# Norms and gated unit between the products of an input projection, and a four-tile-deep first norm

### What does this kernel compute?

```python
x = layer_norm(x, ln_in_g, ln_in_b)                  # 1024 tokens x 1024
cols = x @ w_in[l]                                   # 18 feature tiles of 128, and 396 columns wanted by token
(a_val, a_gate, b_cols, c_u, c_v, ...) = jnp.split(cols, in_points, axis=-1)
out_a = conv_mixer(a_val, a_gate, ...)               # silu(group_norm(conv31(val * sigmoid(gate))))
out_b, v_first = rwkv7_mixer(b_cols, ...)            # token shift, normalised keys, recurrence over chunks
out_c = gmlp_mixer(c_u, c_v, ...)                    # gelu(u) * (tril(w_s) @ layer_norm(gelu(v)) + b_s)
out_d = nsa_mixer(...)                               # three kinds of attention
mix = jnp.concatenate([out_a, out_b, out_c, out_d], axis=-1) @ w_out[l]
x = layer_norm(ALPHA * x + mix, ...)                 # then memory attention and the experts
```

### Which lines change?

The first norm gets eight buffers: all input tiles are loaded at once, the tile after next is transposed while the next is measured, and ScalarE does the centring and scaling that VectorE did. The first two half tiles of the projection are cut into four pieces between the last transposes. The order of the output tiles becomes convolution first, then the 396 token-major columns, made with the tokens stationary and the weights moving (192 products of 396 columns in the eight PSUM banks, no transposes back), then the rest. The group norm, the gated unit and the keys' sums go between the products of the last eight tiles; the block of its own is gone, and so is the half norm at the start of the recurrence. (`GroupNorm.means` is split in `means` and `variances`; its bodies are the same.)

```diff
...
+    ORDER = (0, 4, 9, 10, 1, 5, 6, 7, 2, 3, 8)
+    BY_TOKEN = 2
+    AFTER = BY_TOKEN + 2
     with ExitStack() as ctx:
-        xin, xln, gb = actT[:, 0:2, :], actT[:, 2:4, :], actT[:, 4:6, :]
-        staged = xin
+        xin, xln, gb = head, rest, actT[:, 4:6, :]
...
+                sp.dma_start(xin[:, t, :], A["x"][t]).then_inc(x_in[t], 16)
+                if t == 4:
...
+            for i in range(1, NWT // 2):
                 for j in range(2):
                     sp.wait_ge(w_split, 2 * i + (j - 1))
-                    sp.dma_start(w_raw[:, j, :, :], A["w_t"][bass.ds(2 * i + j, 1), :, :].rearrange(
-                        "o p (k c) -> p (o k) c", k=KT)).then_inc(w_in[j], 16)
+                    if BY_TOKEN <= i < AFTER:
+                        k = 2 * (2 * (i - BY_TOKEN) + j)
+                        sp.dma_start(w_raw[:, j, :, :].rearrange("p (m k) c -> p m (k c)", m=NBACK),
+                                     A["w_t"][NPT:NWT, :, k * P:(k + 2) * P].rearrange("m p x -> p m x")).then_inc(w_in[j], 16)
+                    else:
+                        sp.dma_start(w_raw[:, j, :, :], A["w_t"][2 * ORDER[i] + j].rearrange("p (k c) -> p k c", k=KT)).then_inc(w_in[j], 16)
+                if i == 1:
+                    sp.wait_ge(ln_done, TT)
+                    for n, (to, name) in enumerate(((wsT, "gmlp_wT"), (gm_gb, "gmlp_ln"), (bs, "gmlp_bs"))):
+                        sp.dma_start(to, A[name]).then_inc(gm_in[n], 16)
+                    sp.dma_start(conv_gn, A["conv_gn"]).then_inc(conv_gn_in, 16)
...
+            def measure(t):
+                st = stat[:, t % 2, :]
+                dve.wait_ge(x_in[t], 16)
+                for n in range(2):
+                    link(nc.vector.bn_stats(st[:, 6 * n:6 * n + 6], xin[:, t, n * HALF:(n + 1) * HALF]))
+                nc.vector.bn_aggr(st[:, 12:14], st[:, 0:12]).then_inc(var_ready, 1)
+            def shift_of(t):
+                st = stat[:, t % 2, :]
+                dve.wait_ge(std_ready, t + 1)
+                link(nc.vector.reciprocal(st[:, 15:16], st[:, 14:15]))
+                nc.vector.tensor_scalar(st[:, 12:13], st[:, 12:13], st[:, 15:16], -1.0, ALU.mult, ALU.mult).then_inc(shift, 1)
+            measure(0)
             for t in range(TT):
-                j = t % 2
-                dve.wait_ge(x_in[j], 16 * (t // 2) + 16)
-                normalise(nc, dve, link, xin[:, j, :], stat[:, j, :], gb[:, 0, :], var_ready, std_ready, t + 1, normed)
-                if t:
-                    rest_of_x(t - 1)
-            rest_of_x(TT - 1)
+                if t + 1 < TT:
+                    measure(t + 1)
+                shift_of(t)
+                if t >= 2:
+                    rest_of_x(t - 2)
+                if t == 0:
+                    dve.wait_ge(gb_in, 16)
+                dve.wait_ge(centred, t + 1)
+                nc.vector.tensor_tensor(xin[:, t, :], xin[:, t, :], gb[:, 0, :], ALU.mult).then_inc(normed, 1)
+            for t in range(TT - 2, TT):
+                rest_of_x(t)
...
+            dve.sem_inc(conv_done, 1)
...
+                if n == 6:
+                    measure_values()
                 for j in range(2):
-                    dve.wait_ge(proj_kept[j], at // 2 + 1)
+                    dve.wait_ge(proj_kept[j], ORDER.index(at // 2) + 1)
...
+            normalise_values()
+            norm.centre(dve, link)
+            for n in range(4):
...
+            mix()
...
+            def centre(t):
+                st = stat[:, t % 2, :]
+                act.wait_ge(shift, t + 1)
+                nc.scalar.activation(xin[:, t, :], xin[:, t, :], ACT.Identity, scale=st[:, 15:16], bias=st[:, 12:13]).then_inc(centred, 1)
+            root(0)
+            for t in range(TT):
+                if t >= 2:
+                    keep(t - 2)
+                if t + 1 < TT:
+                    root(t + 1)
+                centre(t)
+                if t in (2, 3):
+                    act.wait_ge(w_in[t - 2], 16)
+                    nc.scalar.copy(w_hi[:, t - 2], w_raw[:, t - 2]).then_inc(w_rounded, 1)
+            for t in range(TT - 2, TT):
+                keep(t)
+            def evacuate(i, js=range(2)):
+                for j in js:
+                    n = 2 * ORDER[i] + j
+                    dst = head[:, n, :] if n < NHEAD else rest[:, n - NHEAD, :]
+                    act.wait_ge(proj_done[j], i + 1)
+                    nc.scalar.copy(dst, ps[:, 2 * j:2 * j + 2, :].rearrange("p b n -> p (b n)")).then_inc(proj_kept[j], 1)
...
+            for n in range(TT):
+                t = (n + 4) % TT
+                if n < TT - 1:
+                    act.wait_ge(nat_done, n + 1)
+                else:
+                    act.wait_ge(proj_done[1], AFTER)
+                last = nc.scalar.copy(nat[:, t, :], ps[:, n, 0:NNAT])
+                if n in (1, 3):
+                    last.then_inc(proj_kept[n // 2], 2)
+            last.then_inc(nat_kept, 1)
+            act.wait_ge(nat_kept, 1)
+            v = nat[:, :, 0:256]
+            nc.scalar.activation(v, v, ACT.Gelu_apprx_tanh).then_inc(gelu_v, 1)
+            for i in range(AFTER, AFTER + 4):
+                evacuate(i)
+            act.wait_ge(v_var, TT)
+            nc.scalar.activation(mv[:, :, 2], mv[:, :, 1], ACT.Sqrt, bias=M.ln_eps).then_inc(v_std, 1)
             act.wait_ge(shifted, 1)
             nc.scalar.activation(rest[0:HD, RW_LORA, :], rest[0:HD, RW_LORA, :], ACT.Tanh)
             nc.scalar.activation(rest[:, RW_GD, :], rest[:, RW_GD, :], ACT.Sigmoid)
+            evacuate(AFTER + 4)
+            for j in range(2):
+                act.wait_ge(proj_kept[j], AFTER + 5)
+            u = head[:, GM_U:GM_U + 2, :]
+            nc.scalar.activation(u, u, ACT.Gelu_apprx_tanh).then_inc(gelu_u, 1)
+            norm.roots(act)
+            evacuate(AFTER + 5, range(1))
             act.wait_ge(kk_sum, 1)
             nc.scalar.activation(kk_tmp, ps[:, 4:8, :].rearrange("p (c b) n -> p c (b n)", c=2), ACT.Sqrt,
                                  scale=float(HD)).then_inc(kk_norm, 1)
-            for m in range(NBACK):
-                keep_back(m)
-                if m + 2 < NBACK:
-                    stage_tile(m + 2)
-            for j in range(2):
-                act.wait_ge(x0_out[j], 16 * (TT // 2))
+            evacuate(AFTER + 5, range(1, 2))
+            act.wait_ge(conv_gn_in, 16)
+            for n, part in enumerate(norm.parts):
+                act.wait_ge(conv_normed, n + 1)
+                nc.scalar.activation(part, part, ACT.Silu, scale=conv_gn[:, n // 2, 0:1], bias=conv_gn[:, n // 2, 1:2])
+            evacuate(AFTER + 6)
...
+                if t >= TT // 2:
+                    j, part = (t - TT // 2) // 2, t % 2
+                    if part == 0:
+                        pe.wait_ge(x_split, TT // 2)
                         pe.wait_ge(w_split, j + 1)
-                        project(j, 0)
...
+            def by_token(i, j):
+                n = 2 * (i - BY_TOKEN) + j
+                pe.wait_ge(w_split, 2 * i + (j + 1))
+                parts = [w[:, j].rearrange("p (k m) c -> p k (m c)", m=NBACK) for w in (w_hi, w_lo)]
+                for at in range(TT):
+                    bank = (at + 4) % TT if n == 0 else at
+                    t = (bank + 4) % TT
+                    if n == 0 and bank in (0, 2):
+                        pe.wait_ge(proj_kept[bank // 2], BY_TOKEN)
+                    for k in range(2):
+                        for z, (left, right) in enumerate(((x_hi, 0), (x_hi, 1), (x_lo, 0))):
+                            mm = nc.tensor.matmul(ps[:, bank, 0:NNAT], left[:, 2 * n + k, t * P:(t + 1) * P],
+                                                  parts[right][:, k, 0:NNAT], start=n == k == z == 0, stop=n == 3 and k == 1 and z == 2)
+                    if n == 3 and at < TT - 1:
+                        mm.then_inc(nat_done, 1)
+                mm.then_inc(proj_done[j], 1)
+            for j in range(2):
+                project_tile(1, j)
+            for i in range(BY_TOKEN, AFTER):
+                for j in range(2):
+                    by_token(i, j)
+            with pe.Fori(AFTER, AFTER + 4) as i:
                 for j in range(2):
                     project_tile(i, j)
-            def turn_back(m):
-                j = m % 2
-                pe.wait_ge(proj_kept[j], NPT // 2 + m // 2 + 1)
-                if m < 2:
-                    pe.wait_ge(kk_norm, 1)
-                else:
-                    pe.wait_ge(nat_kept, m - 1)
+            pe.wait_ge(conv_done, 1)
+            pe.wait_ge(nat_kept, 1)
+            norm.means(pe, M.mean64)
+            for j in range(2):
+                project_tile(AFTER + 4, j)
+            norm.variances(pe, M.mean64)
+            project_tile(AFTER + 5, 0)
+            pe.wait_ge(kk_sq, 1)
+            pe.wait_ge(norm.std_ready, 4)
+            for n in range(4):
```

(136 more changed lines are left out.)

169 lines of the change are left out of this document (31 added, 138 removed).

### What does the profiler show before the change?

One profiled execution on the slowest core, in us unless ns is written; L12 is line 12 of the kernel. 1 busy time (PEld: TensorE's weight loads), 2 busy tenths in 40 slices (PEclk: granted clock), 3 DMA queues, 4 the chain that ended last, 5 costly groups with the idle time before them and its releaser, 6 DMA issues. The chain is left out here.

```text
span 1902.2 us, 25656 instructions
## 1 busy us (share of the span) xinstructions
PE 1606.8 (84%) x10061; PEld 1213.8 (64%) x10062; DVE 960.6 (51%) x1434; ACT 549.5 (29%) x800; POOL 308.6 (16%) x239
## 2 busy tenths in 40 slices
PE   2799995778999549983995999999739999999987
PEld 2688873455665238981783765678527777777753
DVE  6202998534432775547440220145364748555857
ACT  2111001322233331112110211121134647554753
POOL 3233430420000020002225400002200000000011
PEclk9899997879999779997997999999859999999999
DMA  5211110300000000002225710112237758857885
GB/s 179 90 44 44 54 35 0 123 0 1 1 1 1 27 1 3 3 3 91 98 78 193 265 66 13 53 55 89 83 159 289 291 216 310 330 194 313 336 323 213
DMA packets 39851, 221.93 MB, mean 117 GB/s; under 512 B 6753, under 2 KB 7521, under 8 KB 31201
## 3 DMA queue, kind: packets, MB, share of 16 engines
q1 hardware_dynamic: 23216, 162.44, 22.7%
q0 software_dynamic: 9648, 33.75, 5.0%
q10 hardware_dynamic: 6912, 24.68, 3.2%
HBM read 183.10 MB, written 37.75 MB: 116 GB/s over the span
## 5 line engine op out<-in xcount | busy, mean ns | idle before, releaser
L2127 PE MATMUL ps<-ex_w_hi,ex_x_hi 128*128 128x512 f32 x352 | 140.3, 399 | 4.3 <-DVE ex_x_lo L2071 4.3
L296 PE MATMUL ps<-x_hi,w_hi 128*128 128x512 f32 x352 | 141.3, 401 | 2.4 <-DVE x_lo L169 2.4
L296 PE MATMUL ps<-x_lo,w_hi 128*128 128x512 f32 x352 | 140.2, 398 | 0.0
L2127 PE MATMUL ps<-ex_w_lo,ex_x_hi 128*128 128x512 f32 x352 | 140.1, 398 | 0.0
L296 PE MATMUL ps<-x_hi,w_lo 128*128 128x512 f32 x352 | 140.1, 398 | 0.0
L2127 PE MATMUL ps<-ex_w_hi,ex_x_lo 128*128 128x512 f32 x352 | 139.9, 398 | 0.0
L1711 PE MATMUL ps<-actT,xa_wq 128*128 128x512 f32 x256 | 110.5, 592 | 0.0
L73 POOL TENSOR_TENSOR o_y<-o_z,o_gb 128x1024 f32<-128x1024 f32 x16 | 48.3, 3022 | 371.7 <-DVE o_z L67 371.7
L192 DVE SCALAR_TENSOR_TENSOR head<-actT,conv_w,head 128x1024 f32<-128x1024 f32 x60 | 99.7, 1702 | 1.1
L1649 DVE COPY xa_qT<-ps 128x1024 f32<-128x1024 f32 x4 | 4.9, 1225 | 167.2 <-PE ps L1711 167.2
L1711 PEld LDWEIGHTS ps<-actT,xa_wq 128*128 128x128 f32 x256 | 48.6, 190 | 59.5 <-issue 59.3
(11 more groups left out here) (441 smaller groups left out, 3586.6 us busy)
## 6 DMA issues: line engine op xcount, KB each, us to landing
w_gate<-in_moe_wg SPq DMA_DIRECT2D x16, 2048.0 KB, 8.2
w_up<-in_moe_wu SPq DMA_DIRECT2D x16, 2048.0 KB, 10.9
w_down<-in_moe_wd SPq DMA_DIRECT2D x16, 2048.0 KB, 12.6
y_dram<-ex_y ACTq DMA_DIRECT2D x23, 512.0 KB, 10.9
w_raw<-in_w_t SPq DMA_DIRECT2D x22, 512.0 KB, 3.6
y_dram<-xa_zero_row POOLq DMA_DIRECT2D x17, 512.0 KB, 12.6
o_res<-x_dram SPq DMA_DIRECT2D x16, 512.0 KB, 3.3
x_dram<-o_y ACTq DMA_DIRECT2D x16, 512.0 KB, 2.9
```

The costliest lines, as they stand in the source:

```text
L296: mm = nc.tensor.matmul(ps[:, 2 * j + n, :], left[:, j, k, :], right[:, k, half], start=k == x == 0, stop=k == KT - 1 and x == 2)
L2127: mm = nc.tensor.matmul(ps[:, bank, :], left[:, k, :], right, start=k == z == 0, stop=k == KT - 1 and z == 2)
```

### What were the times without the change?

| what | value |
|---|---|
| profiled execution | 1904.13 us, span 1902.2 us, mean granted clock 0.928 |
| busy: PE, DVE, ACT, POOL | 1606.8, 960.6, 549.5, 308.6 us |
| PE in 100 to 150 us, 150 to 200 us | busy all of it, granted clock 1.00 |
| evacuations of output tiles (ACT L246) | at 106.45, 117.61, 128.77 us |
| the 31 taps (DVE L190, L192) | 179.94 to about 282.2 us |
| last evacuation of a staged tile before the keys' sums | 284.84 us |
| group norm's products (PE L868, L871) | 5.22 and 3.73 us |
| the gated unit's mixing products (PE L968) | 5.53 us |
| reciprocal for the keys (DVE L217) | 12.96 us |
| first instruction of VectorE in the attention stage | 343.18 us |

### What happened to the run time?

Change in run time: -3.9%.

The changed kernel took 1828.69 us (median of four, 1825.24 to 1833.39) against 1903.1 us (1900.47 to 1906.93) for the kernel before: ratio 0.9609, 95% interval 0.9577 to 0.9642, so 74.4 us less. The profiled execution took 1825.27 us, its span is 1823.5 us, 78.7 us less than the span before. The four executions of the changed kernel fall into two pairs: 1825.24 and 1825.27 us at a mean granted clock of 0.943, 1832.11 and 1833.39 us at 0.938 and 0.937. The profiled one is of the shorter pair, which is why the profiles differ by 78.7 us and the medians by 74.4.

What follows compares the result with a forecast made beforehand. Bounds: the first norm's chain, then TensorE's product stream up to the attention; afterwards the gated unit's block and VectorE's work. 18 + 25 + 2 + 28.9 + 1.7 = about 76 us; 1902.9 - 76 = 1827 us, range 1812 to 1845.

Steps and rivals of the forecast that it cites:

- The first norm: Kernel's start: some 4.8 us a tile instead of 6.2, starting 3 us earlier; last half of the transposes ends some 18 us sooner.
- The stream: Projection's products up to the attention: waits and products saved, less 12.5 us of inserted work, net 25 us gained.
- the price of the work inserted between the output tiles: In the projection's stream: group norm's two sets of products, about 3.5 us each, and mixing, 5.5 us, add 12.5 us.
- the way to a slower kernel: In the stream, TensorE waits for late VectorE before inserted products, granted clock drops: about 1910 us; chance of slower 0.01.
- the token-major products: In the projection: 192 of 396 columns instead of 512 save at most 10 us; 7 taken, as weight loads may bound.
- the mixing products: Gated unit's mixing, inserted into the projection's stream: adds 5.5 us.
- the wait for the keys' squares: In the projection's stream: this 23.8 us wait goes, because the convolution starts about 90 us earlier.
- turns back: In the projection's stream: four turns back and the slow clock after the wait give some 7 us together.
- The 2 us at the stage's tail: End of the stage before the attention: 2 us gained beside the stream's net 25 us.
- The gated unit's block: After the attention, from 622.27 to 651.15 us: the block goes whole, 28.9 us gained.
- The half norm behind the sigmoids: Recurrence's start: the half norm hid behind sigmoids ending at 665.4 us against VectorE's 667.15, so only 1.7 us gained.

### Why was the prediction right?

**The total.** 1827 us were predicted, in a range of 1812 to 1845, and 1828.69 us measured. The sum was 18 + 25 + 2 + 28.9 + 1.7 = 76 us; 74.4 us were gained. That it came within 2 us is in part luck. In the profiled executions the spans differ by 78.7 us: the stretch of TensorE's work up to the attention gained 7 us less than predicted, and the attention stage, which the sum did not have at all, gave 7.2 us by a higher granted clock.

**The main cause.** The time fell because TensorE's stream lost its idle stretches at the start, in the middle and after the attention. By kernels with parts of the change: the order of the output tiles alone, convolution first, saves 28.5 us (1874.13 us); the token-major columns on top 15.0 us (1856.62 us); the deeper first norm 19.3 us (taken out of the changed kernel, it took 1847.96 us, 19.8 us of saving less); and the move of the group norm and the gated unit into the stream 11.6 us (with them back in a block of their own, 1839.81 us). Each saving is uncertain by 3.5 to 6.7 us to either side; the traces put the order at 28.3 us and the token-major columns at 14.2 us up to the attention's start. The largest single part is the reordering, which removes one 23.8 us wait of TensorE for VectorE's squares of the keys and the slow clock behind it, because the 31 taps of the convolution, which VectorE has to finish before the keys, begin earlier: at 112 us instead of 180 us with the order alone, at 92 us in the changed kernel.

**The first norm, predicted 18 us: right.** The cadence fell from 6.2 to 4.65 us a tile (4.8 was said), VectorE started its first tile at 4.96 instead of 9.09 us, and the last transposed tile came 18.3 us sooner.

**The stream, predicted net 25 us and 2 at the tail: too high by 7 us.** From the last transposed tile to the attention's start it went from 275.6 to 255.7 us, 20.0 us less. The step that failed is the price of the work inserted between the output tiles (the group norm's means and variances, and the gated unit's mixing). The prediction counted only TensorE's own products (12.5 us) and took for granted that VectorE would be ready. VectorE was not: it came to the group norm after the taps, the shifts, the keys and the values, and TensorE waited 10.9 us in front of the variances, whose products then took 5.56 us, where the means had taken 3.59 us, at a mean granted clock of 0.66 and at the pace of VectorE's squares. With 7 taps left out of the convolution the wait was gone and the attention began 12.9 us sooner, so the backlog is the cause. How much of it is only the order in VectorE's queue, in which the values' 10.1 us stand in front of the centring, no run shows. The prediction had named this mechanism, but only as the way to a slower kernel and not as a term. Two smaller sizes ran the other way: the token-major products save 10.1 us, not 7 (0.180 us a product against 0.2325 us), so the weight loads did not bound them; and the mixing products took 3.7 us where 5.5 had been taken from a stretch at the slow clock. What is left: 23.8 (the wait for the keys' squares) + 10.1 + 4.0 (turns back) + 3.2 (keys' sums, 6.8 to 3.6 us) - 10.9 (the new wait) - 3.6 (means) - 5.6 (variances) - 3.7 (mixing) = 17.3 us. The other 2.7 us lie at the projection's start, which the prediction did not count: from the last transposed tile to the second output tile's evacuation it took 13.9 us instead of 16.6, as TensorE no longer stands still there and then works at a granted clock of 0.51. The 2 us at the stage's tail had no row behind them, and the list needs none.

**The gated unit's block, predicted 28.9 us: right as a term, and only a part of a trade.** The recurrence's preparation starts 28.7 us earlier against the attention's end (30.15 us became 1.45 us). But the same work costs 23.6 us in the stream: with the block put back, the attention began 23.6 us earlier, at 281.3 us. By the stages the move is thus worth 28.7 + 2.1 (next paragraph) - 23.6 = 7.2 us; executions of the two kernels at a like granted clock differ by 7 to 8 us, the savings by 11.6 us. It is worth 7 to 12 us, not 29. The prediction's own terms, 28.9 + 1.7 - 12.5, would have made it 18 us.

**The half norm behind the sigmoids, predicted 1.7 us: right.** From the preparation's start to the loop's masks 47.4 us became 45.2 us, 2.1 us less.

**What made up for the stream.** The profiled attention stage, whose code didn't change, took 270.65 us instead of 277.8. Its work on the other engines is the same to 0.2 us; TensorE's busy time fell from 241.00 to 233.97 us while the granted clock rose from 0.92 to 0.95. Windows over that stage, one row each of the kernel before, the changed one, the one with the order alone, the one with the old norm, the one with the block back, the one with norm and block back, and the one with seven taps done twice (the second figure is TensorE's busy time, the third from the right the granted clock):

```profile
343.18:621.00 277.82, 241.00 (x1039) 152.88 (x1039) 110.70 (x255) 81.48 (x144) 44.19 (x50) 0.92 0.06 22
```

```profile
304.93:575.58 270.65, 233.97 (x1039) 149.35 (x1039) 110.82 (x255) 81.48 (x144) 44.24 (x50) 0.95 0.06 22
```

```profile
314.93:590.74 275.81, 237.95 (x1039) 151.55 (x1039) 110.85 (x255) 81.50 (x144) 44.24 (x50) 0.93 0.06 22
```

```profile
325.60:601.50 275.90, 240.97 (x1039) 153.15 (x1039) 110.76 (x255) 81.32 (x144) 44.15 (x50) 0.92 0.06 22
```

```profile
281.32:550.35 269.03, 232.40 (x1039) 148.54 (x1039) 110.86 (x255) 81.51 (x144) 44.25 (x50) 0.96 0.06 22
```

```profile
300.70:571.30 270.60, 233.77 (x1039) 149.44 (x1039) 110.79 (x255) 81.51 (x144) 44.29 (x50) 0.96 0.06 22
```

```profile
321.07:596.73 275.66, 240.43 (x1039) 152.58 (x1039) 110.86 (x255) 81.51 (x144) 44.25 (x50) 0.93 0.06 22
```

The same 1039 products take 269 to 278 us, and the stage's length follows the granted clock. No part of the change is seen to fix which it will be: the changed kernel had 270.65 us, with only its old norm back 275.9 us, and with only seven taps repeated 275.66 us. Executions of one and the same kernel differ as much: the changed one's four took 1825.24 and 1825.27 us at a mean granted clock of 0.943, and 1832.11 and 1833.39 us at 0.938 and 0.937. Each row is one execution, so whether the change as a whole favours the better clock stays open. The Trainium skill ("TensorE: Matmul & The Clock Gate", section on the clock gate) says that the gate has two levels and that the same kernel can warm up after a different number of products from run to run; the rows agree in that the clock differs while the work does not.

### What carries over to other kernels?

Before work is moved from a stretch where TensorE idles into a stretch where it is busy, add up the chain of the other engine that feeds it there, from its first instruction to the release: here the visible gain of 29 us was worth 7 to 12 us, since VectorE's queue in the stream was already full. Look first at the order of the products: which of them feeds the longest chain on another engine; to make that one first gave 28.5 us with a few lines changed. Compare the granted clock of stages whose code is the same, too, before a difference is credited to a change: here one such stage differed by 7 us. And when an experiment alters values that decide how much work a later stage does (a router), compare it at a mark ahead of that stage, or add work that leaves the result alone.

### What did the hardware show that was not expected?

**VectorE and GpSimd take turns.** In the changed kernel VectorE's token shifts were stretched where GpSimd worked on the next weights beside them. The timelines of both engines, first VectorE, then GpSimd:

```profile
200.74 4.69 DVE L325 SCALAR_TENSOR_TENSOR head<-actT,rwkv_mu,head 128x1024 f32<-128x1024 f32 x2
...
210.39 3.01 DVE L322 TENSOR_TENSOR actT<-rest 128x2046 f32<-128x2046 f32 x1
213.32 2.36 DVE L323 TENSOR_SCALAR actT<-rest 128x2 f32<-128x2 f32 x1
```

```profile
200.76 2.40 POOL L203 TENSOR_TENSOR w_lo<-w_raw,w_hi 128x1024 fp32r<-128x1024 f32 x1
209.46 1.79 POOL L198 CAST w_hi<-w_raw 128x1024 fp32r<-128x1024 f32 x1 [6.30 <-PE ps L442]
211.33 4.33 POOL L203 TENSOR_TENSOR w_lo<-w_raw,w_hi 128x1024 fp32r<-128x1024 f32 x1
```

The two multiplications of the first row take 2.48 us elsewhere and 4.69 us beside GpSimd's 2.40 us; the instruction on two elements, 0.16 us elsewhere, ends at 215.68 us, just when GpSimd's ends (215.66 us), and that one had itself grown from 2.4 to 4.33 us under VectorE's subtraction. In all the four shifts took 28.8 us here and 21.9 us in the kernel with 7 taps done twice, where GpSimd was idle beside three of them. It bears on the 10.9 us wait too: right in front of the centring, the eight scalings of the values took 5.49 us beside GpSimd's weights (235.28 to 238.84 us), and 2.67 us in the kernel before, where GpSimd did nothing beside them. The Trainium skill ("SBUF — State Buffer", section on who interferes with whom) calls the pair of ports that the two share an exclusive lock, which one of them holds for its whole instruction while the other blocks; on these rows the trace agrees.

**A product of 396 columns costs its columns.** 192 products came every 0.180 us, 0.776 of the 0.2325 us of a product of 512 columns (396 / 512 is 0.773), though a weight load in front of each is recorded with 0.188 us. The recorded loads fill that stretch whole (34.68 of the 34.70 us from 85.3 us on, where 29.20 of 36.04 us are filled beside products of 512 columns), so whether still fewer columns would come as cheaply no run shows. The median load and product of those columns, in the view of that line:

```profile
L483 PEld LDWEIGHTS ps<-w_hi,x_hi x64: 188/188/189, 85.1 to 119.2; 128*128 128x128 f32 x64
L483 PE MATMUL ps<-w_hi,x_hi x64: 342/343/343, 85.3 to 119.3; 128*128 128x396 f32 x64
```
